# Moving the residual half of LayerNorm 1 into attention, an in-place router stage and a two-bit top-k

### What does this kernel compute?

```
h      = LN(x; emb)                                # x: 8 x 2048 x 1024 float32
proj   = h @ w_in                                  # q, kv latents, rope key, conv channels
groups = concat(mla_attention(proj), conformer_conv(proj))
mix    = groups @ w_o
h      = LN(alpha * h + mix; ln1)
aff    = softmax(h @ w_router)                     # 16 experts
gates, idx = top_k(aff.T, 256)                     # each expert picks 256 of 2048 tokens
y      = (silu(xg @ w_gate) * (xg @ w_up)) @ w_down    # xg = h[idx]; d_ff 2048
h      = LN(alpha * h + scatter_add(gates * y); ln2)
```

### What was edited?

x tiles, embedding gain and bias and the constants of LayerNorm 1 are loaded in POOL's queue during attention, between casts; DVE makes alpha g0 (x rs + nm) of 11 tiles there from the kept `rsA` and `nmA`, and of the other five in the router stage. s4 is gone: each tile's attention output is transposed inside s5. The bias rows become one matmul with 64 rows. The tile in `xs` is updated in place by all engines (no separate z or r), and it has 16 buffers. The logits are computed with the router weights stationary, as 16 x 128, get their bias in ScalarE's copy and are transposed back. The top-k tries three thresholds a round and takes two bits, 14 rounds. `PRE` is every third chunk from 7 on, 19 instead of 20; casts are issued 8, 3 and 8. Chunk 0 is loaded at the start of s5.

```diff
-PRE = [c for c in range(E * NCH) if c % 16 in (2, 5, 8, 11, 14)]
+PRE = [c for c in range(7, E * NCH) if c % 3 == 1]
...
-        cast_chunks(e, 0, 5)
+        cast_chunks(e, 0, 8)
...
-        cast_chunks(e, 5, 11)
+        cast_chunks(e, 8, 11)
...
+    NXE = 11
+    xs = [ar.alloc("xs", [128, D], F32) for _ in range(NXE)]
...
-        cast_chunks(e, 11, len(PRE))
+        for dst, src in ((g0, g0_d), (b0x, b0_d), (g1, g1_d), (b1, b1_d), (g1pk, g1pk_d), (b1pk, b1pk_d)):
+            e.dma_start(out=dst[:], in_=src).then_inc(ld_s5, 16)
+        e.dma_start(out=wr[:], in_=wr_d.rearrange("(k p) f -> p k f", p=128)).then_inc(ld_s5, 16)
+        for t in range(NXE):
+            if t == NXE - 1:
+                e.wait_ge(dve_p5, 4)
+            e.dma_start(out=xs[t][:], in_=x_d[t * 128:(t + 1) * 128, :]).then_inc(ld_xe[t // 4], 16)
+            if t % 4 == 3:
+                cast_chunks(e, 11 + t // 4, 12 + t // 4)
+        cast_chunks(e, 13, len(PRE))
...
+    def scaled_x(e, t):
+        if t < NXE:
+            e.wait_ge(ld_xe[t // 4], 16 * len(range(t // 4 * 4, min(t // 4 * 4 + 4, NXE))))
+        else:
+            e.wait_ge(ld_row[t - NR1], row_loads((NR1,), t - NR1) + 16)
+        e.tensor_scalar(out=xs[t][:], in0=xs[t][:], scalar1=rsA[:, t:t + 1], scalar2=nmA[:, t:t + 1], op0=ALU.mult, op1=ALU.add).then_inc(dve_xn, 1)
+        e.wait_ge(dve_xn, t + 1)
+        e.tensor_tensor(out=xs[t][:], in0=xs[t][:], in1=g0[:], op=ALU.mult).then_inc(dve_xg, 1)
...
+            if g == 8:
+                e.wait_ge(ld_s5, 112)
+                e.tensor_scalar(out=g0[:], in0=g0[:], scalar1=ALPHA, scalar2=None, op0=ALU.mult).then_inc(dve_p5, 1)
+                e.tensor_scalar(out=b0x[0:64, :], in0=b0x[0:64, :], scalar1=ALPHA, scalar2=None, op0=ALU.mult).then_inc(dve_p5, 1)
+                e.wait_ge(dve_p5, 2)
+                e.tensor_copy(out=bhl[:], in_=b0x[0:64, :]).then_inc(dve_p5, 1)
+                e.wait_ge(dve_p5, 3)
+                e.tensor_tensor(out=bhl[32:64, :], in0=b0x[32:64, :], in1=bhl[32:64, :], op=ALU.subtract).then_inc(dve_p5, 1)
+            if g == 10:
+                e.tensor_scalar(out=g1[:], in0=g1[:], scalar1=ALPHA, scalar2=None, op0=ALU.mult).then_inc(dve_p5, 1)
+                e.tensor_scalar(out=b1[:], in0=b1[:], scalar1=ALPHA, scalar2=None, op0=ALU.mult).then_inc(dve_p5, 1)
+                for k in range(8):
+                    e.tensor_scalar(out=wrg[:, k, :], in0=wr[:, k, :], scalar1=g1pk[:, k:k + 1], scalar2=None, op0=ALU.mult).then_inc(dve_p5, 1)
+            if g >= 9 and g % 2 == 1 and (g - 9) // 2 < NXE:
+                scaled_x(e, (g - 9) // 2)
...
-    def pe_s4(e):
...
-    def act_s4(e):
...
+    NAT = 4
+    attnT = [ar.alloc("attnT", [128, 4, 128], BF16) for _ in range(NAT)]
...
     def sp_s5(e):
-        gate(e, end_s4)
-        for dst, src in ((g0, g0_d), (b0, b0_d)):
-            e.dma_start(out=dst[:], in_=src).then_inc(ld_s5, 16)
-        e.dma_start(out=wr[:], in_=wr_d.rearrange("(k p) f -> p k f", p=128)).then_inc(ld_s5, 16)
-        for dst, src in ((g1, g1_d), (b1, b1_d), (g1pk, g1pk_d), (b1pk, b1pk_d)):
-            e.dma_start(out=dst[:], in_=src).then_inc(ld_s5, 16)
-        for t in range(NRX):
-            e.dma_start(out=xt5[t][:], in_=x_d[t * 128:(t + 1) * 128, :]).then_inc(ld_xb[t], 16)
+        gate(e, end_s3)
+        for t in range(NXE, NT):
+            e.dma_start(out=xs[t][:], in_=x_d[t * 128:(t + 1) * 128, :]).then_inc(ld_row[t - NR1], 16)
         for t in range(NT):
-            if t + NRX < NT:
-                e.wait_ge(dve_z, 2 * t + 2)
-                e.dma_start(out=xt5[t % NRX][:], in_=x_d[(t + NRX) * 128:(t + NRX + 1) * 128, :]).then_inc(ld_xb[t % NRX], 16)
             e.wait_ge(pool_r, 2 * t + 2)
-            e.dma_start(out=macc[t * 128:(t + 1) * 128, :], in_=r1[t % 2][:]).then_inc(st_macc[t % 2], 16)
+            e.dma_start(out=macc[t * 128:(t + 1) * 128, :], in_=xs[t][:]).then_inc(st_macc, 16)
...
     def pool_s5(e):
+        gate(e, end_s3)
+        e.memset(o32[:], 1.0 / 32.0).then_inc(pool_o32, 1)
+        load_chunk(e, 0)
+        e.wait_ge(dve_p5, 6)
+        for t in range(NT):
+            e.wait_ge(act_h1b, t + 1)
+            e.wait_ge(pe_zT, t + 1)
+            e.tensor_tensor(out=xs[t][:], in0=xs[t][:], in1=g1[:], op=ALU.mult).then_inc(pool_r, 1)
+            e.wait_ge(pool_r, 2 * t + 1)
+            e.tensor_tensor(out=xs[t][:], in0=xs[t][:], in1=b1[:], op=ALU.add).then_inc(pool_r, 1)
+    def pe_s5(e):
+        gate(e, end_s3)
+        def turn_attn(t):
+            if t >= 1:
+                e.wait_ge(act_at, t)
+            for c in range(4):
+                i_ = e.transpose(out=bankb(6)[:, c * 128:(c + 1) * 128], in_=attn_tok[:, t, c * 128:(c + 1) * 128], identity=identb[:])
+            i_.then_inc(pe_at, 1)
+        def project(t):
+            e.wait_ge(act_at, t + 1)
+            if t >= 2:
+                e.wait_ge(dve_z, 2 * (t - 1))
+            for half in range(2):
+                pw = bank(2 * (t % 2) + half)
+                hs = slice(half * 512, (half + 1) * 512)
+                for k in range(8):
+                    src = attnT[t % NAT][:, k, :] if k < 4 else convT[:, k - 4, t * 128:(t + 1) * 128]
+                    e.matmul(pw, lhsT=src, rhs=wo[:, k, hs], start=(k == 0), stop=False)
+                e.matmul(pw, lhsT=o32[:], rhs=bhl[:, hs], start=False, stop=True).then_inc(pe_wo, 1)
+        def turn_z(t):
+            e.wait_ge(act_zn, t + 1)
+            if t >= 1:
+                e.wait_ge(act_h1T, t)
+            for k in range(8):
+                i_ = e.transpose(out=pst[2][:, k * 128:(k + 1) * 128], in_=xs[t][:, k * 128:(k + 1) * 128], identity=identf[:])
+            i_.then_inc(pe_zT, 1)
+        def logits_T(t):
+            e.wait_ge(act_h1T, t + 1)
+            if t >= 1:
+                e.wait_ge(act_se, t)
+                e.wait_ge(dve_mx, t)
+            for k in range(8):
+                i_ = e.matmul(bank(7)[0:E, 0:128], lhsT=wrg[:, k, :], rhs=h1T[t % 2][:, k * 128:(k + 1) * 128], start=(k == 0), stop=(k == 7))
+            i_.then_inc(pe_lg, 1)
+        def logits_back(t):
+            e.wait_ge(act_lg, t + 1)
+            e.transpose(out=bank(7)[:, 128:128 + E], in_=lgT[t % 2][:], identity=identf[0:E, 0:E]).then_inc(pe_lb, 1)
+        e.wait_ge(ld_const, 48)
+        e.wait_ge(dve_p5, 14)
+        e.wait_ge(pool_o32, 1)
+        for k in range(8):
+            i_ = e.matmul(bank(7)[0:E, 0:1], lhsT=wr[:, k, :], rhs=b1pk[:, k:k + 1], start=(k == 0), stop=(k == 7))
+        i_.then_inc(pe_brow, 1)
+        turn_attn(0)
+        e.wait_ge(ld_wo, 16)
+        e.wait_ge(dve_bc, 1)
+        for w in range(NT + 3):
+            if w + 1 < NT:
+                turn_attn(w + 1)
+            if w < NT:
+                project(w)
+            if 0 <= w - 3:
+                logits_T(w - 3)
+            if 0 <= w - 2 < NT:
+                turn_z(w - 2)
+            if 0 <= w - 3:
+                logits_back(w - 3)
...
+    def act_s5(e):
+        gate(e, end_s3)
+        def copy_attn(t):
+            e.wait_ge(pe_at, t + 1)
+            if t >= NAT:
+                e.wait_ge(pe_wo, 2 * (t - NAT) + 2)
+            e.activation(out=attnT[t % NAT][:], in_=bankb(6)[:, 0:512].rearrange("p (k c) -> p k c", c=128), func=AF.Copy).then_inc(act_at, 1)
+        copy_attn(0)
+        e.wait_ge(dve_bc, 1)
+        for w in range(NT + 3):
+            if w + 1 < NT:
+                copy_attn(w + 1)
+            t = w - 3
+            if t >= 0:
+                e.wait_ge(pe_lg, t + 1)
                 if t >= 2:
+                    e.wait_ge(pe_lb, t - 1)
+                e.activation(out=lgT[t % 2][:], in_=bank(7)[0:E, 0:128], func=AF.Identity, bias=bcol[:], scale=1.0).then_inc(act_lg, 1)
+            t = w
             if t < NT:
                 T = lnC[t % NRL]
                 e.wait_ge(dve_cag, t + 1)
                 e.activation(out=T["sd"][:], in_=T["mv"][:, 1:2], func=AF.Ln, bias=epsln[:], scale=1.0).then_inc(act_cl, 1)
                 e.wait_ge(act_cl, t + 1)
                 e.activation(out=T["rs"][:], in_=T["sd"][:], func=AF.Exp, scale=-0.5).then_inc(act_crs5, 1)
+                e.wait_ge(dve_cnm, t + 1)
+                e.activation(out=xs[t][:], in_=xs[t][:], func=AF.Identity, bias=T["nm"][:], scale=T["rs"][:]).then_inc(act_zn, 1)
+                e.wait_ge(act_zn, t + 1)
+                e.activation(out=h1b[:, t, :], in_=xs[t][:], func=AF.Copy).then_inc(act_h1b, 1)
+            t = w - 2
             if 0 <= t < NT:
                 e.wait_ge(pe_zT, t + 1)
                 if t >= 2:
                     e.wait_ge(pe_lg, t - 1)
                 e.activation(out=h1T[t % 2][:], in_=pst[2][:], func=AF.Copy).then_inc(act_h1T, 1)
+            t = w - 3
+            if t >= 0:
                 e.wait_ge(dve_ng, t + 1)
                 if t >= 2:
                     e.wait_ge(dve_aff, t - 1)
```

(47 more changed lines are left out.)

305 lines of the change are left out of this document (76 added, 229 removed).

### Where does the old version spend its time?

One profiled execution on the slowest core, in us unless ns is written; L12 is line 12 of the kernel. 1 busy time (PEld: TensorE's weight loads), 2 busy tenths in 40 slices (PEclk: granted clock), 3 DMA queues, 4 the chain that ended last, 5 costly groups with the idle time before them and its releaser, 6 DMA issues.

```text
span 2176.2 us, 32888 instructions; the slowest of 8 cores (2151.3 to 2176.2 us)
## 1 busy us (share of the span) xinstructions
PE 1626.8 (75%) x12421; PEld 1102.3 (51%) x12596; DVE 607.5 (28%) x1535; ACT 721.0 (33%) x1049; POOL 310.2 (14%) x258
## 2 busy tenths in 40 slices
PE   3999588787771299826999987898787897879820
PEld 1444233454441144625777766676565675657620
DVE  7431267111110365443112211112111211111128
ACT  3513356798881154401222211121121111211123
POOL 0101220100000176500011010001010010011015
PEclk8999799899995677557999999999999998989965
DMA  8899189999999722196899999999999999999946
GB/s 190 158 109 114 31 97 107 111 123 110 109 110 115 151 97 78 58 188 103 182 203 206 194 201 202 195 199 192 194 209 189 199 188 187 221 180 204 172 123 229
DMA packets 47097, 338.88 MB, mean 156 GB/s; under 512 B 8288, under 2 KB 9696, under 8 KB 28640
## 3 DMA queue, kind: packets, MB, share of 16 engines
q0 software_dynamic: 22960, 223.68, 70.3%
q1 hardware_dynamic: 23984, 113.09, 16.0%
HBM read 508.00 MB, written 96.47 MB: 278 GB/s over the span
## 4 chain that ended last, share of the span: by engine, by line
PE 58%; ACT 12%; DVE 10%; issue 9%; another core or an unknown queue 5%; SPq 3%; DMA 1%; POOL 1%; DVEq 0%; ACTq 0%; POOLq 0%
PE ps L1433 11%; PE ps L1435 11%; PE ps L1414 10%; PE ps L1450 9%; ACT ptb L949 8%; PE ps L499 4%; SPq L1059 3%; PE ps L922 1%; PE ps L440 1%; PE ps L442 1%; PE ps L1107 1%; PE ps L640 1%; PE ps L1125 1%; PE ps L1351 1%
## 5 line engine op out<-in xcount | busy, mean ns | idle before, releaser
L1433 PE MATMUL ps<-xgT,wgu 128*128 128x256 bf16 x2048 | 276.8, 280 | 111.6 <-DMA wgu<-w_gu 94.3
L1518 DVE TENSOR_TENSOR actT<-ps,sa 128x256 bf16<-128x256 f32 x256 | 108.7, 425 | 871.2 <-ACT sa L1478 850.2
L1478 ACT ACTIVATE sa<-ps 128x256 f32<-128x256 f32 x256 | 98.3, 384 | 679.0 <-PE ps L1435 678.9
L1433 PEld LDWEIGHTS ps<-xgT,wgu 128*128 128x128 bf16 x2048 | 202.7, 100 | 192.5 <-issue 125.5
L1435 PE MATMUL ps<-xgT,wgu 128*128 128x256 bf16 x2048 | 275.0, 279 | 0.0
L1450 PE MATMUL ps<-wdb,actT 128*128 128x512 bf16 x929 | 243.0, 383 | 20.9 <-DMA wdb<-w_down 15.5
L949 ACT ACTIVATE ptb<-ps 128x1536 bf16<-128x1536 f32 x171 | 231.6, 1501 | 28.3 <-PE ps L922 28.1
L1414 PE MATMUL ps<-Pm,h1b 128*128 128x256 bf16 x2048 | 228.7, 274 | 0.0
L1435 PEld LDWEIGHTS ps<-xgT,wgu 128*128 128x128 bf16 x2048 | 205.3, 100 | 28.6
L1414 PEld LDWEIGHTS ps<-Pm,h1b 128*128 128x128 bf16 x2048 | 201.6, 98 | 27.6
L922 PE MATMUL ps<-qT,kT 128*128 128x512 bf16 x469 | 135.0, 392 | 42.5 <-ACT ptb L949 33.6
(11 more groups left out here) (217 smaller groups left out, 1652.3 us busy)
## 6 DMA issues: line engine op xcount, KB each, us to landing
wgu<-w_gu POOLq DMA_DIRECT2D x44, 2048.0 KB, 61.1
wdb<-w_down POOLq DMA_DIRECT2D x44, 1024.0 KB, 69.6
w_gu_bf<-w_gu POOLq DMA_DIRECT2D x20, 2048.0 KB, 129.2
wgu<-w_gu_bf SPq DMA_DIRECT2D x20, 2048.0 KB, 21.9
w_down_bf<-w_down POOLq DMA_DIRECT2D x20, 1024.0 KB, 138.1
wdb<-w_down_bf SPq DMA_DIRECT2D x20, 1024.0 KB, 32.4
xt<-x SPq DMA_DIRECT2D x32, 512.0 KB, 7.1
moe_acc<-r SPq DMA_DIRECT2D x16, 512.0 KB, 3.1
```

Source lines behind the costliest of these rows:

```text
L1433: e.matmul(gb[:, 0:CAP], lhsT=wgu[s][:, 0, k, j * 128:(j + 1) * 128], rhs=xgT[:, k, :], start=(k == 0), stop=(k == 7))
L1478: e.activation(out=sa[ft % 2][:], in_=bank(4 + ft % 2)[:, 0:CAP], func=AF.Silu).then_inc(act_sa, 1)
L1518: e.tensor_tensor(out=actT[n % 4][:], in0=bank(4 + ft % 2)[:, CAP:2 * CAP], in1=sa[ft % 2][:], op=ALU.mult).then_inc(dve_at, 1)
```

### How fast was the old version?

| | us |
|---|---|
| median of 3 runs | 2190.9 |
| lowest, highest | 2188.57, 2226.79 |
| the profiled execution | 2177.22 |
| its span, slowest core (6) | 2176.2 |
| spans of the other cores | 2151.3 to 2170.9 |

### Faster or slower?

| | before | after |
|---|---|---|
| median of four runs beside each other, us | 2208.85 | 2083.99 |
| lowest, highest | 2188.57, 2251.24 | 2077.23, 2126.83 |
| span of the profiled execution, slowest core | 2176.2 | 2089.3 |
| spans of all cores | 2151.3 to 2176.2 | 2057.3 to 2089.3 |

What follows compares the result with a forecast made beforehand. The expert weight stream bounds the kernel, with everything before the first freed weight slot serial ahead of it; 93 + 20.5 = 113.5 off 2176.2 gives span 2062.7, plus 1.0 and 13.7 makes 2077 us, range 2048 to 2126.

Steps and rivals of the forecast that it cites:

- The likeliest case: Whole kernel: router pass 93 us earlier and top-k 20.5 us shorter, giving 2077 us; chance 62%, own range 2050 to 2105.
- x tile 11: Start of router pass: DVE's first instruction waits for this load until 675 us (660 to 694), tile 2's sum at 698.
- The rival by which tile 11 is not held: Router start: casts do not delay the load, there by 660; 18 us more gained, 2059 us; chance 6%.
- The period: Router pass, time per tile: 8.8 us (7.8 to 12) instead of 11.11, alternating between 7.8 and 8.7.
- the rival that priced them at 9.5: Router logits: f32 matmuls with 128 moving columns cost the whole 512-column price, 15.5 us per tile, 2284 us; chance 3%.
- the long period: Router pass: affinities meet POOL each time, TensorE at 1.2 GHz in half the tiles; period 11.5 to 12, 2116 us; 16%.
- the low clock: Router pass: all tiles at 1.2 GHz, TensorE alone 15.2 us per tile, gain 25.5, 2165 us; chance 5%.
- The drain: Router pass's end: last pipeline steps from tile 15's sum take 21 us (16 to 25), ending the pass at 833.
- The top-k: After the router pass: 14 rounds of 3.27 us (3.0 to 3.6), 45.8 in all, saving 20.5 (16 to 24).
- The experts: Expert stretch: weight stream sets its length, DMA share still 1.0, length unchanged near 1020 us.
- The rival that the stream gives the top-k back: Experts: f32 loads outlast 92 us or the expert stream loses as much; gain 93, 2098 us; chance 8%.
- The front: Attention: constants and x loads among casts delay no step; first projection within 5 us of attention's end, near 653.

Runs made afterwards that it cites:

- e3: Changed kernel with the old top-k (28 rounds, one threshold each, f32 matmul); median 2090.38 us, ratio 0.9583 to before.
- e4: Changed kernel with the old choice of precast chunks, without chunk 2, 19 of them; median 2068.07 us of two runs.
- e5: Changed kernel with VectorE computing the LayerNorm shift of a tile before the softmax operations of tile t-4; median 2065.71 us, ratio 0.9477 to before.
- e1: Changed kernel with x tiles 11 to 15 scaled in router steps 5 to 9 instead of 0 to 4, loads unmoved; median 2033.48 us, ratio 0.9313.
- e2: Changed kernel with its 19 casts issued 5, 6 and 8 instead of 8, 3 and 8; 2116.28 us in one run.
- e10: e1 with POOL's two operations per tile cut from 1024 to 32 columns, output not the reference's; median 2027.12 us, ratio 0.9252 to before.
- e12: e1 with the affinity alone moved from VectorE to ScalarE, the shift left on VectorE; median 2039.57 us, ratio 0.9367 to before.
- e6: e1 with the LayerNorm shift put before the softmax on VectorE, as in e5; median 2039.39 us, ratio 0.9354 to before.
- e9: e1 with the softmax of tile t-4 as the last work of VectorE's iteration; median 2043.03 us, ratio 0.9326 to before.

### Why the prediction came out as it did

**The likeliest case was the right one, and its sum was 26.6 us short in the span.** Three places, from the profiled pair: the pass ended at 852.8 instead of 833 (+19.8), the slot came 86.3 after it instead of 92.5 (-6.2), and from the first refill to the end of the span it took 1150.2 us where the sum leaves 1137.2 (+13.0; the kernel before had 1136.9). That they partly cancel is luck.

**x tile 11, the step that missed most before the experts.** The prediction put it at 675 by reasoning that casts end at 671, and let only tiles 12 and 13 share the engines with chunk 0. (Its own terms, 619, 19, 30 and 3, do make 671, though the text gives the 30 for all loads.) It came at 689.7, inside the bound of 694, and tile 2's sum was at 713.1, not 698 (685 to 720): +15. The packets show both halves of the miss. Casts' packets of 32 KB thin out from 670, but the last one ends at 689.2, 18 us after the forecast; and chunk 0's, of 16 KB, stand beside tile 11's rows from 669.6. In e3, e4 and e5 the last cast's packet ends at 676 to 678 in the mean of the cores, here at 689, and their x waits are 5 to 9 us shorter. No run took chunk 0 out, so the share of each stays open. The mechanism (bytes ahead of the load, the wait at VectorE's first instruction) is shown by e1 and e2. The rival by which tile 11 is not held falls: 34.9 us stand against 2. What was wrong in the working with the packet rule of the Trainium skill (DMA: Bandwidth & Descriptors, Queues, rings and completion order) was to let all eight rows of an engine pass in one turn. That the engines take turns packet by packet this trace bears out (203 against 201), but a turn of SP's queue brought about one row of 4 KB here, not nine or more.

What I didn't see is that this wait was not worth its place: the prediction named it, priced it at 20 us and never asked what needs tile 11. The chance to save 36.6 us was in the order of one engine's instructions.

**The period.** 8.50 against 8.8 (-3.9 us in 13 tiles), and the two kinds of tile forecast, 7.8 and 8.7, are 7.6 and 9.3. But the mechanism was incomplete: I took VectorE's and ScalarE's loop as the slow tile's bound, with the affinity's 2.0 us in it. The run without collisions shows 7.6 for TensorE and nothing of the other loop; a caught operation reaches TensorE through the exponential and the PSUM bank it frees. The f32 logits with stationary router weights cost 1.92 us for 16 instructions (e1_late_x's timeline, above), forecast 1.8; the rival that priced them at 9.5 falls. So do those of the long period and of the low clock: granted was 0.94. (In the rival of 9.5 the period at the lower clock, "doubled" to about 24, is not twice 15.5, which is 31; nothing hangs on it.)

**The drain** from tile 15's sum took 29.2 us (823.6 to 852.8), forecast 21 (16 to 25), so it lies above its bound: POOL's last operation ends at 849.4, then comes a wait of 3.4 for the store of the last tile, which the sum did not have.

**The top-k** round took 2.89, forecast 3.27 (3.0 to 3.6), below its bound: I added 0.5 for each more count, and it is 0.40; from the copy to the comparison it took 0.97 us before and 0.61 now, where I had counted 0.2 less. 14 rounds: 5.3 of the 6.2 us.

**The experts** were to stay the same. The slowest core's took 13.3 us more, the mean of the cores 7.7. Since the same code of this stage took 1038.2 to 1050.7 us in the kernels of the table and e1 has 1040.9, that is not shown to be a cost of the change. The rival that the stream gives the top-k back is not borne out: e1 and e10 shortened the pass by 37 and 50 us and their experts' stretches were shorter than after's. The DMA share stayed at 1.01, and TensorE's waits for weights are 91.7 us, before 94.3.

**The front** held: no wait for LayerNorm's constants in attention, its end 1.8 us later than before, casts at share 1.00 through the old gap, the first projection at 657.6, 3.0 us after attention's end.

### What carries over to other kernels?

A wait is worth only what needs the data: when a prefetched load is late, look first whether its consumer stands too early in an in-order engine, since moving it costs little (5 of 41 us here). A VectorE operation of 0.2 us that can meet a long GpSimd one has a price of up to two microseconds if another engine waits behind it; in these runs changing the order moved the collision, and only another engine, or less GpSimd work, took it away. And compare stages over all cores when totals of two executions differ by chance as much as the edit is worth.

### What did the runs show of the hardware that was not expected?

The affinity's multiplication, 128 x 16, took 0.23 us alone and up to 2.40 beside a GpSimd operation of 2.35; the shift of 128 x 1 from two SBUF operands 0.16 and up to 2.33; the 128 x 1024 product of two SBUF tiles 1.23 and 3.18. In the same stretches the sum with an operand in PSUM stayed near 0.69, 0.74 at most, and the reciprocal at 0.16 to 0.17. The Trainium skill (SBUF — State Buffer, SBUF: two separate sides) says that VectorE and GpSimd share one port pair by an exclusive lock, which VectorE needs in its two-port modes or with two SBUF inputs. The rows agree; which mode the affinity's multiplication, with one large operand, ran in no row shows. That GpSimd's operations are the cause e10 shows: with them at 0.25 us none of VectorE's is caught.

With the affinity taken away from VectorE the shift began to be caught (0.86 us in the mean of 8 in e12, 0.15 of 9 in e1). The collisions come with the pipeline's rhythm and are not independent odds: so I read it that moving the operations (e6, e9) or taking one away (e12) gained nothing.

In these traces two queues with work share the DMA engines by packets and not by bytes: 203 to 201 in the changed kernel, and 126 to 125 in e2 beside casts alone, at 32 KB against 4. A load in rows of 4 KB paid for each row with one large packet of the other queue.
